# A four-layer decoder trunk on eight cores: five input buffers, output staged in the mixer's buffer, sixteen warm-up matmuls

**Profile.** How to read it: one execution, slowest core, us unless ns; L and a number is a source line. 1 busy time by engine, 2 the same in 40 slices (tenths; PEclk the granted TensorE clock), 3 DMA queues, 4 the chain that set the end, 5 groups by cost and what they waited for, 6 DMA issues and landing times.

```text
span 4058.9 us, 66572 instructions; the slowest of 8 cores (4023.6 to 4058.9 us)
## 1 busy us (share of the span) xinstructions
PE 3331.3 (82%) x18008; PEld 1595.0 (39%) x18008; DVE 1868.4 (46%) x3940; ACT 1374.8 (34%) x2260; POOL 427.7 (11%) x476
## 2 busy tenths in 40 slices
PE   3444689787998889887988799888988898879987
PEld 1333334344443434343434444443434343444434
DVE  0313256234654466345543465446534554346544
ACT  1111322334224433443224422443334333442244
POOL 1000000011002200120002100220012000210021
PEclk7776699877997799878997799778987899879978
DMA  9999632983322233312332243223331233213221
GB/s 184 203 181 207 175 127 104 179 154 145 145 107 103 99 128 116 137 63 104 145 125 84 84 146 111 98 97 123 115 144 64 104 137 134 84 68 144 87 103 43
DMA packets 88444, 497.52 MB, mean 123 GB/s; under 512 B 10768, under 2 KB 31248, under 8 KB 64400
## 3 DMA queue, kind: packets, MB, share of 16 engines
q0 software_dynamic: 74256, 411.84, 34.9%
q1 hardware_dynamic: 13824, 81.42, 6.2%
HBM read 504.52 MB, written 60.82 MB: 139 GB/s over the span
## 4 chain that ended last, share of the span: by engine, by line
PE 56%; DVE 18%; DMA 10%; ACT 6%; issue 5%; another core or an unknown queue 4%; DVEq 1%; POOL 1%; SPq 0%; ACTq 0%; POOLq 0%
PE pb L575 11%; PE pb L643 11%; PE pb L482 7%; PE pb L502 6%; PE pb L759 6%; DVE sA L523 4%; ACT h L463 3%; DVE tmp L459 3%; PE pb L542 3%; DVE sB L523 3%; PE pb L706 2%; PE pb L671 2%; DMA W<-a_w_out 2%; DMA W<-ada_w 2%
## 5 line engine op out<-in xcount | busy, mean ns | idle before, releaser
L482 PE MATMUL pb<-h,W 128*128 128x512 bf16 (+1 forms) x2304 | 557.5, 397 | 177.9 <-DMA W<-a_w_in 94.8
L643 PE MATMUL pb<-h,W 128*128 128x512 bf16 x2048 | 502.9, 402 | 59.3 <-ACT h L463 46.6
L575 PE MATMUL pb<-m,W 128*128 128x512 bf16 (+1 forms) x2304 | 481.8, 371 | 57.9 <-DMA W<-a_w_out 51.0
L502 PE MATMUL pb<-h,W 128*128 128x512 bf16 (+1 forms) x2304 | 483.0, 368 | 0.0
L482 PEld LDWEIGHTS pb<-h,W 128*128 128x128 bf16 x2304 | 238.1, 104 | 491.1 <-issue 278.3
L687 DVE TENSOR_TENSOR pT<-pe,E 128x512 bf16<-128x512 bf16 x256 | 186.6, 729 | 524.7 <-ACT pe L683 524.7
L437 ACT ACTIVATE xsq<-xs 128x512 bf16<-128x512 f32 (+1 forms) x280 | 164.1, 609 | 719.2 <-DVE xs L579 580.8
L312 POOL DMA_DIRECT2D W<-wscr x146 | 78.1, 535 | 2774.4 <-PE pb L542 798.0
L459 DVE SCALAR_TENSOR_TENSOR tmp<-xs,gs,rs 128x512 f32<-128x512 f32 (+1 forms) x344 | 237.1, 730 | 262.8 <-ACT rs L445 223.1
L575 PEld LDWEIGHTS pb<-m,W 128*128 128x128 bf16 x2304 | 226.8, 99 | 310.3 <-issue 68.6
L643 PEld LDWEIGHTS pb<-h,W 128*128 128x128 bf16 x2048 | 207.3, 101 | 354.9 <-issue 147.4
(11 more groups left out here) (85 smaller groups left out, 3054.1 us busy)
## 6 DMA issues: line engine op xcount, KB each, us to landing
W<-wscr POOLq DMA_DIRECT2D x146, 2048.0 KB, 8.2
wscr<-W SPq DMA_DIRECT2D x19, 2048.0 KB, 14.2
WG<-wscr POOLq DMA_DIRECT2D x16, 2048.0 KB, 9.8
W<-ada_w POOLq DMA_DIRECT2D x12, 2048.0 KB, 34.6
stg_in<-xh SPq DMA_DIRECT2D x34, 512.0 KB, 5.1
W<-a_w_in POOLq DMA_DIRECT2D x16, 1024.0 KB, 49.7
y<-stg_out SPq DMA_DIRECT2D x32, 512.0 KB, 3.8
W<-a_w_out POOLq DMA_DIRECT2D x4, 2048.0 KB, 44.3
```

The lines of the kernel that those rows point to most:

```text
L482: S.add("pe", lambda e, b=b, k=k, j=j: e.matmul(pb[b][:, :T], lhsT=w3[:, k, j * 128:(j + 1) * 128], rhs=h[:, k, :T], start=(k == 0), stop= ...
L502: S.add("pe", lambda e, b=b, k=k, j=j: e.matmul(pb[b][:, :T], lhsT=w3[:, k, 512 + j * 128:512 + (j + 1) * 128], rhs=h[:, k, :T], start=(k ...
L575: S.add("pe", lambda e, b=b, k=k, c=c, w3=w3: e.matmul(pb[b][:, :T], lhsT=w3[:, k % 8, c * 128:(c + 1) * 128], rhs=m[:, k, :T], start=(k = ...
L643: S.add("pe", lambda e, b=b, k=k, c=c, w3=w3: e.matmul(pb[b][:, :T], lhsT=w3[:, k, c * 128:(c + 1) * 128], rhs=h[:, k, :T], start=(k == 0) ...
```

**Starting point.**

| before | |
|---|---|
| times of two runs, us | 4064.41 and 4359.49 (median 4211.95) |
| profiled execution, us (its slowest core's span) | 4060.41 (4058.9) |
| spans of the eight cores, us | 4023.6 to 4058.9 |
| TensorE matmuls busy | 3331.3 us, 82% |
| VectorE, ScalarE, GpSimd busy | 46%, 34%, 11% |
| the chain that ended last, by engine | PE 56%, DVE 18%, DMA 10%, ACT 6%, issue 5% |
| loads of `stg_in`: count, issue to landing | 34, 5.1 us |
| stores of `y`: count, issue to landing | 32, 3.8 us |

**Computes.**

```python
for l in range(DEPTH):                      # 4
    shift, scale, gate = jnp.split(c_act @ ada_w[l] + ada_b[l], 3, axis=-1)
    if l < N_A:                             # 2
        h = modulate(rmsnorm(x, norm_g[l]), shift, scale)
        y = pool_mixer(h, a_w_in[l], a_w_group[l], a_scale[l], a_w_out[l])
    else:
        if l == N_A:
            kb, vb = shared_kv_blocks(x, c_act, kv_norm_g, kv_ada_w, kv_ada_b, w_kv)
        j = l - N_A
        h = modulate(rmsnorm(x, norm_g[l]), shift, scale)
        y = swa_sink_mixer(h, kb, vb, pos_bias, mask, b_w_in[j], b_sinks[j], b_w_out[j])
    x = x + gate[:, None, :] * y
return rmsnorm(x, final_g)
```

**Change tried.** The input staging has five buffers and no longer three, and the first five loads are issued at the start. The two output buffers (8 KB per partition together) are gone: the four blocks of a tile are staged in four separate parts of `m`, the mixer's buffer, seen as f32; the stores use the same two DMA channels as before. In `front_h` there are now six warm-up matmuls in place of eight, which as before wait for `pb[0]` to be read, and ten more that also wait for `rs`.

```diff
-        stg_in = sb("stg_in", [128, 3, D], F32)
-        stg_out = sb("stg_out", [128, 2, D], F32)
+        NSTG = 5
+        stg_in = sb("stg_in", [128, NSTG, D], F32)
...
-            s_ = n % 3
+            s_ = n % NSTG
...
-        issue_load()
-        issue_load()
-        issue_load()
+        for _ in range(NSTG):
+            issue_load()
...
-        def keep_warm(n=8):
+        def keep_warm(n=8, extra=()):
             for _ in range(n):
                 S.add("pe", lambda e: e.matmul(pb[0][:, :].rearrange("p (a b) -> p a b", a=2), lhsT=ones[:],
                                                rhs=E[:, 0:2, :], start=True, stop=True),
-                      reads=["E", "ones"], writes=[("pb", 0)])
+                      reads=["E", "ones"] + list(extra), writes=[("pb", 0)])
 
         def front_h(T, gcol, scol, warm=True):
             if warm:
-                keep_warm()
+                keep_warm(6)
+                keep_warm(10, extra=["rs"])
...
-                s_ = gbi % 3
+                s_ = gbi % NSTG
...
-                so = stcount["i"] % 2
-                stcount["i"] += 1
+                so_ap = m[:, 4 * blk:4 * blk + 4, :].rearrange("p a b -> p (a b)").bitcast(F32)
+                so_keys = [("m", 4 * blk + i_) for i_ in range(4)]
...
-                            out=stg_out[:, so, hc * 512:(hc + 1) * 512], in0=pb[b][:, :],
+                            out=so_ap[:, hc * 512:(hc + 1) * 512], in0=pb[b][:, :],
...
-                            reads=[("pb", b), "rst", "fgb"], writes=[("stg_out", so)])
+                            reads=[("pb", b), "rst", "fgb"], writes=so_keys)
                 r0 = t0 - HALO + blk * 128
-                S.add("sp", lambda e, so=so, r0=r0: e.dma_start(out=y[r0:r0 + 128, :], in_=stg_out[:, so, :]),
-                      reads=[("stg_out", so)], chan=("sty", so))
+                S.add("sp", lambda e, so_ap=so_ap, r0=r0: e.dma_start(out=y[r0:r0 + 128, :], in_=so_ap),
+                      reads=so_keys, chan=("sty", blk % 2))
```

More of the change, by code:

```diff
@@ L843, in build_nc @@
                     if raw_out:
-                        S.add("dve", lambda e, b=b, hc=hc, so=so: e.tensor_copy(
-                            out=stg_out[:, so, hc * 512:(hc + 1) * 512], in_=pb[b][:, :]),
-                            reads=[("pb", b)], writes=[("stg_out", so)])
-                    else:
-                        S.add("dve", lambda e, b=b, hc=hc, so=so, blk=blk: e.scalar_tensor_tensor(
-                            out=stg_out[:, so, hc * 512:(hc + 1) * 512], in0=pb[b][:, :],
+                        S.add("dve", lambda e, b=b, hc=hc, so_ap=so_ap: e.tensor_copy(
+                            out=so_ap[:, hc * 512:(hc + 1) * 512], in_=pb[b][:, :]),
+                            reads=[("pb", b)], writes=so_keys)
+                    else:
+                        S.add("dve", lambda e, b=b, hc=hc, so_ap=so_ap, blk=blk: e.scalar_tensor_tensor(
+                            out=so_ap[:, hc * 512:(hc + 1) * 512], in0=pb[b][:, :],
                             scalar=rst[:, blk:blk + 1], in1=fgb_sb[:, hc * 512:(hc + 1) * 512],
                             op0=ALU.mult, op1=ALU.mult),
-                            reads=[("pb", b), "rst", "fgb"], writes=[("stg_out", so)])
+                            reads=[("pb", b), "rst", "fgb"], writes=so_keys)
                 r0 = t0 - HALO + blk * 128
-                S.add("sp", lambda e, so=so, r0=r0: e.dma_start(out=y[r0:r0 + 128, :], in_=stg_out[:, so, :]),
-                      reads=[("stg_out", so)], chan=("sty", so))
+                S.add("sp", lambda e, so_ap=so_ap, r0=r0: e.dma_start(out=y[r0:r0 + 128, :], in_=so_ap),
+                      reads=so_keys, chan=("sty", blk % 2))
         if verbose:
```

**Estimate beforehand.** The prediction took TensorE's waits at the seam and the low clock in the fronts as the cost: 65 + 44 - 10, about 100 us off 4064 us, giving 3965 us, range 3900 to 4030.

**After the run.** The edit saved 2.3% of the run time.

The median of the changed kernel is 3965.12 us (11 runs), that of the kernel before 4130.5 us (10 runs). The ratio of the comparable runs is 0.9767, with a 95% interval of 0.9751 to 0.9783: at the median of those of before, 4054 us, it is 94 us less, about 3960 us. In some executions of either kernel the cores of one die have a lower granted clock and take longer (the 4359.49 us of before is one of them), and comparisons leave these out; the profiled execution of the changed kernel, 3998.18 us, has a little of it, so that lines of after are read from core 1, on the die without it.

The account below looks back on a forecast made before the run.

Parts of the forecast that it names:

- the seam between tiles: Between tiles, where only transposes and evictions run: four parts of `m` and five input buffers gain about 65 us.
- the fronts of the layers: Front of each sub-layer, 40 in eight large tiles: extra warm-ups gain 44 us, less some 10 us for held-up matmuls.
- both waits: At the seam: third block's eviction waits 5.29 us for a store, fourth block's transposes 5.39 us for a load; both go.
- the 79.6 us: TensorE's waits over the run: 51.5 us before input transposes for loads, 28.1 us for output evictions; about 65 counted as gain.
- evictions would then pace the seam: At the seam, once both waits go, VectorE's and ScalarE's evictions set the pace, so about 65 of 79.6 us count.
- half of the loss goes: In each front about 2.2 us is lost to the low clock; eight more matmuls recover 1.1 us, 44 us over 40 fronts.
- The price for held-up matmuls: Where a front starts at the low clock, extra warm-ups may hold up the real matmuls: some 10 us back.
- The way to the other side: Fronts' clock falls anyway, only later, and the seam returns half its gain to evictions: 4020 us; chance of within 2% 0.35.

**Why the prediction was right in its sum and wrong in its parts.**

**The time.** Forecast were 3965 us, some 100 us off; measured were about 3960 us, a ratio of 0.9767 (0.9751 to 0.9783), 94 us off. Two terms were mis-sized in opposite directions: the seam between tiles was put about 15 us too low and the fronts of the layers about 17 us too high. That the two errors cancel is luck.

**The main cause is the seam between tiles, from the last residual update of one tile to the last input copy of the next: it took 22.7 us and takes 11.3 us, seven times, about 80 us on the cores compared.** (At the end of the run the last eviction is 1 us sooner, but the last store lands only 0.4 us sooner.) Before, the third block's eviction waited for a store to free its buffer, and the fourth block's input for a load that was issued late. With both parts of the seam alone, and the warm-ups of before, the seam was 11.1 us, and the kernel's ratio 0.9834 (0.9753 to 0.9916). The prediction named both waits and was right that they go, but took 65 of the 79.6 us for which TensorE stood there, on the ground that evictions would then pace the seam. This step failed: in the changed kernel eight evictions run without a gap in 6.27 us, transposes and copies overlap with them, the chain of waits goes through TensorE's transposes (5.20 and 2.42 us) and through no eviction of VectorE, and the last copy ends 2.4 us after the last eviction. The term was 65 us and should have been about 80.

**The two waits are coupled through the queue that issues stores and loads, that of SyncE.** The prediction took the fourth block's load to wait for a free buffer. The trace of the kernel before shows another wait (core 5; start us, us, engine, line, operation, count):

```profile
2730.99 8.97 SPq L854 DMA_DIRECT2D y<-stg_out  x4
...
2733.26 1.47 PE L781 MATMUL pb<-ident,stg_in 128*128 128x128 f32 x12
...
2740.46 7.98 SPq L236 DMA_DIRECT2D stg_in<-xh  x4
```

The first eight of these twelve transposes empty the buffer that the load fills, but the load stands in SyncE's list behind the tile's fourth store. On average over the seams of die 0 the buffer was free 6.9 us after the last residual update, the fourth store was issued at 14.0 and the load at 15.0. Whether the load put ahead of the stores would do as well as two more buffers was not tried.

With five input buffers alone the seam shrank by 5.7 us (36 us off in all, 0.9911), with the output in `m` alone by 1.8 us; both together brought 11.4 to 11.6 us, more than the sum. With the output alone VectorE no longer waited, but the tile's third store shares a channel with its first, SyncE's queue waited for the landing (33.4 us in 14 waits), and the load that the next tile needs stood behind it. With a channel for each store the seam was 19.1 us, 3.6 us less than before, and the time 0.9939 of before. In the changed kernel that wait is still in the queue (24.6 us in 14 waits), and costs nothing, since the loads behind it are needed a tile later, some 420 us on. The two parts need each other; the prediction treated them as two waits to be added, which gave nearly the right sum for the pair.

**In the changed kernel the fronts gave half of what was forecast.** The prediction saw rightly that the clock falls to 1.2 GHz while the chunks of `h` trickle in, that 25 matmuls then take 7.59 us where 5.40 would do, and that eight more warm-ups don't close the gap. It then counted half of that loss, 1.1 us in each of 40 fronts, less 10 us: 34 us net. Measured are 2.1 us a tile, about 17 us, on top of the seam; with the warm-ups alone it was 24 us (0.9942, 0.9920 to 0.9964), though the stages of that kernel's profiled cores add up to 34. The step that failed is "half of the loss goes": it took a low clock to cost the same wherever it lies. While `h` trickles in TensorE waits for it anyway, and a low clock there costs nothing; it costs when the matmuls run back to back. In the front of the second pooling layer, core 1, the low stretch was 2416.6 to 2423.4 us before, the matmuls back to back from about 2419 on; after, it is half as long, 2349.0 to 2352.4, but all of it lies in back-to-back work, so that the first 32 matmuls gained nothing (19.0 us from the layer's start to the eviction of the fourth bank, then 18.8). In the first attention layer the fall came later against `h` and cost more: 15.1 us became 15.8. (This layer uses the statistics of the shared part, so its ten extra warm-ups have no new `rs` to wait for; they end 2.7 us after its start, and `h` is complete at 7.9.) Only in the shared part and in the front of the second attention layer, where in a little over half of the tiles the clock no longer fell, was there a gain: 18.1 to 16.9 us and 18.3 to 16.8 us.

That the clock was the reason, and not extra matmuls in the way, was tested with 24 warm-ups behind the wait for `rs` instead of ten: the clock stayed at 1.00 in nearly all of the fronts, and the kernel took 28 us less again (0.9698, 0.9675 to 0.9720). The traces show it directly too: in the first attention layer the last chunk of `h` is there at 7.9 us and the matmul that reads it starts at 8.0 or 8.1, with 8, 16 and 30 warm-ups alike; behind it the clock alone makes the front 15.1, 15.8 or 13.7 us long. The price for held-up matmuls, which the prediction set at 10 us, does not show.

**In the pooling layers the loss only changed its place.** They took 114.2 to 114.7 us (the first) and 112.4 to 112.6 us (the second) in all eight kernels, whatever the clock did in their fronts. With 24 warm-ups behind `rs` the fronts were 1.4 us shorter than in the changed kernel. But later in the layer TensorE stands for VectorE, which is still at the pooling adds; the timeline of that kernel, core 1:

```profile
2283.24 5.34 PE L482 MATMUL pb<-h,W 128*128 128x512 bf16 x24
2290.82 3.02 PE L482 MATMUL pb<-h,W 128*128 128x512 bf16 x8 [2.24 <-DVE m L547]
```

and the chain of waits of the same kernel behind that wait (start us, us, what):

```profile
2290.82 3.02 PE pb L482 x8
2293.83 7.46 PE pb L502 x32
```

In the changed kernel, core 1, the chain has at the same place of the same tile, after a wait of 2.23 us:

```profile
2274.83 1.89 PE pb L482 x8
2276.72 6.91 PE pb L502 x32
```

The 40 matmuls take 10.48 us and not 8.80: the clock, which hadn't fallen in the front, fell here (it was low from 2291.4 to 2294.8), and 1.7 us went again. This is the rule and not one tile: in the 42 pooling layers of die 0 whose matmul records are complete, the 40 matmuls started 1.5 us sooner than in the changed kernel and took 10.3 us instead of 8.8, with a low clock in nine of ten, where the changed kernel had none.

**The way to the other side** was that the clock falls in the fronts all the same, only later, and the seam gives back half of its gain. The first half of it came true in the pooling layers and the first attention layer; the second did not: the seam's 80 us are by themselves about 2% of 4054 us, and the fronts' 17 us bring the rest.

**What to carry to other kernels.**

A wait that is taken from a compute engine may go on in the queue that issues the DMAs: look at what that queue waits for, and at what is issued behind, before two waits are priced apart. A low clock is priced by the matmuls that run back to back in it, not by how long it lasts; moving its beginning later can raise its cost, and filling the gap to its end is what pays. And a fall that is prevented at one place may come at TensorE's next wait, so what counts is the length of the whole layer.

**What the runs showed of the hardware.**

In the front of the second pooling layer warm-ups that end while TensorE still waits moved the fall of the clock rather than prevented it. The Trainium skill's "TensorE: Matmul & The Clock Gate" (Part 1, "What's actually happening") says that the throttled state is the default and that activity releases it. The trace agrees: the granted clock was 0.50 at 2350 us, after four microseconds in which TensorE was about half busy, and stayed 1.00 where the extra warm-ups filled them.

A 512 KB load issued while all four stores of a tile were still to land took 6.2 us from issue to landing, one issued after two of them had landed 4.5 us. The Trainium skill's "Trainium Kernel Development and Optimization" (Key Constraints) says that the DMAs of all issuing queues run on the same 16 engines and interleave; these stores and loads are issued from one queue, and their times agree with sharing. That the sharing is the cause was not tried by itself.
